# The fullest expert of a top-2 mixture in one pass over 192 token slots

### What is the reference?

```python
logits = (hf @ w_router).astype(jnp.float32) + b_router.astype(jnp.float32)
top_v, top_i = lax.top_k(logits, TOP_K)            # TOP_K = 2
gates = jax.nn.softmax(top_v, axis=-1)
combine = jnp.sum(jax.nn.one_hot(top_i, N_EXPERTS) * gates[..., None], axis=1)
for e in range(N_EXPERTS):                         # 8
    y = swiglu(hf, w_e_gate[e], w_e_up[e], w_e_down[e])   # 1024 -> 3584 -> 1024
    out = out + combine[:, e:e + 1] * y
```

### What was edited?

The expert with the most tokens is taken out of the loop and runs once behind it, with up to 192 slots. Its first 128 slots are treated as in the loop. For the other 64, the high and low parts of the tokens are stacked side by side in one 128-column stationary operand, which is multiplied with the high and with the low part of each weight block (2 matmuls for each term in place of 3). The two halves of the result are the products of the high and of the low part. They are added when gate and up are transposed, by a matmul against an identity stacked twice (`twice`), and for the down product by a copy and an addition at the end. If the fullest expert has more than 192 tokens, it has one job in the loop too. The table of jobs is made with more steps, and the slots of the 64 are found and their rows gathered ahead of the loop. Declarations of tiles and semaphores are left out here.

```diff
@@ -642,8 +687,8 @@
             for j in range(2):
                 sp.dma_start(xs_rows[j * P:(j + 1) * P, :], xs[:, j, :]).then_inc(s_xs, 16)
             sp.wait_ge(routed, 3)
-            last = sp.value_load(n_jobs[0:1, 1:2], min_val=EXPERTS - 1, max_val=MAX_JOBS - 1)
-            with sp.Fori(0, last) as job:
+            jobs = sp.value_load(n_jobs[0:1, 0:1], min_val=MIN_JOBS, max_val=MAX_JOBS)
+            with sp.Fori(0, jobs) as job:
                 e0 = sp.value_load(job_table[0:1, 0, bass.ds(job, 1)], min_val=0, max_val=EXPERTS - 1)
                 for b in range(RAW, EB):
                     sp.wait_ge(lo_ready, job * EB + (b - RAW + 1))
@@ -653,9 +698,10 @@
                     sp.wait_ge(lo_ready, job * EB + (b + EB - RAW + 1))
                     expert_block(e1, b)
 
-            for b in range(RAW, EB + AHEAD):
-                sp.wait_ge(lo_ready, last * EB + (b - RAW + 1))
-                expert_block(EXPERTS - 1, b % EB)
+            e = sp.value_load(job_table[0:1, 0, bass.ds(jobs, 1)], min_val=0, max_val=EXPERTS - 1)
+            for b in range(RAW, EB):
+                sp.wait_ge(lo_ready, jobs * EB + (b - RAW + 1))
+                expert_block(e, b)
             sp.wait_ge(all_written, 1)
 
 
...
 
                 pool.wait_ge(held_step, count)
                 pool.tensor_tensor(held[:, :], spare[:, 0:1], spare[:, 1:2], ALU.add).then_inc(held_step, 1)
 
+            pool.wait_ge(slots_c, 3)
+            pool.indirect_dma_start(xrow_c[:, :], None, xs_rows[:, :], bass.IndirectOffsetOnAxis(slot_from_c[:, 0:1], 0)).then_inc(s_gather_c, 16)
             pool.tensor_tensor(held[:, :], spare[:, 0:1], spare[:, 1:2], ALU.add).then_inc(held_step, 1)
 
...
+
+            pool.wait_ge(y_taken, jobs * 2 + 4)
             pool.wait_ge(s_out, jobs * 16 + 16 * N_OUT)
-            pool.wait_ge(held_step, jobs * 2 + 1)
+            hold_for(jobs * 2 + 1)
+            pool.indirect_dma_start(out[:, :], bass.IndirectOffsetOnAxis(slot_now[:, 0:1], 0), ytok[:, :], None,
+                                    compute_op=ALU.add).then_inc(s_out, 16)
+            pool.wait_ge(y_taken_c, 2)
+            pool.wait_ge(s_out, jobs * 16 + 16 * (N_OUT + 1))
+            hold_for(jobs * 2 + 2)
+            pool.indirect_dma_start(out[:, :], bass.IndirectOffsetOnAxis(slot_to_c[:, 0:1], 0), xrow_c[:, :], None,
+                                    compute_op=ALU.add).then_inc(s_out, 16)
+            pool.wait_ge(s_out, jobs * 16 + 16 * (N_OUT + 2))
+            pool.wait_ge(held_step, jobs * 2 + 3)
             pool.tensor_tensor(held[:, :], spare[:, 0:1], spare[:, 1:2], ALU.add).then_inc(all_written, 1)
 
...
@@ -1092,6 +1156,82 @@
                         down(i - 1)
                 turn_rows()
                 down(FB - 1)
+
+            def more_matmuls(bank, terms, w_h, w_l, first, last):
+
+                n, total = 0, 2 * len(terms)
+                for w in (w_h, w_l):
+                    for x, k, c in terms:
+                        mm = nc.tensor.matmul(bank[:, :], x, w[:, k, c:c + BANK], start=(first and n == 0), stop=(last and n == total - 1))
+                        n += 1
+                return mm
+
+            def product_last(kind, i, bank, bank_c):
+
+                for h in range(2):
+                    b = epos[kind, i, h]
+                    pe.wait_ge(lo_ready, jobs * EB + (b + 1))
+                    parts = weight_rows(w_hi, b), weight_rows(w_lo, b)
+                    ks = range(4 * h, 4 * h + 4)
+                    split_matmuls(bank, [(xg_hi[:, k * P:(k + 1) * P], xg_lo[:, k * P:(k + 1) * P], k - 4 * h, 0) for k in ks],
+                                  *parts, h == 0, h == 1)
+                    if b == 0:
+                        pe.wait_ge(ready_c, 1)
+                    more_matmuls(bank_c, [(xg_c[:, k, :], k - 4 * h, 0) for k in ks], *parts, h == 0, h == 1).then_inc(split_used, 1)
+
+            def turn_last(i):
+
+                pe.wait_ge(hid_done, jobs * FB + (i + 1))
+                for f in range(4):
+                    tr = nc.tensor.transpose(psum[0][:, f * P:(f + 1) * P], ehid[:, f * P:(f + 1) * P], ident[:, :])
+                tr.then_inc(turn_done, 1)
+                pe.wait_ge(gate_taken_c, i + 1)
+                pe.wait_ge(up_taken_c, i + 1)
+                for n, t in enumerate((gate_c, up_c)):
+                    for f in range(4):
+                        c = (4 * n + f) * MORE
+                        mm = nc.tensor.matmul(psum[1][:, c:c + MORE], t[:, f * P:(f + 1) * P], twice[:, :], start=True, stop=True)
+                mm.then_inc(hid_turned_c, 1)
+
+            def down_last(i, h):
+
+                if h == 0:
+                    pe.wait_ge(turn_ready, jobs * FB + (i + 1))
+                    pe.wait_ge(act_ready_c, i + 1)
+                    if i == 0:
+                        pe.wait_ge(y_taken, jobs * 2 + 2)
+                b = epos["d", i, h]
+                pe.wait_ge(lo_ready, jobs * EB + (b + 1))
+                parts = weight_rows(w_hi, b), weight_rows(w_lo, b)
+                first, last = i == 0 and h == 0, i == FB - 1 and h == 1
+                for half in range(2):
+                    mm = split_matmuls(psum[6 + half], [(act_hi[:, i % 2, f * P:(f + 1) * P], act_lo[:, i % 2, f * P:(f + 1) * P], f - 2 * h, half * BANK)
+                                                        for f in range(2 * h, 2 * h + 2)], *parts, first, last)
+                if last:
+                    mm.then_inc(down_done, 1)
+                for half in range(2):
+                    mm = more_matmuls(psum[4 + half], [(act_c[:, i % 2, f, :], f - 2 * h, half * BANK) for f in range(2 * h, 2 * h + 2)],
+                                      *parts, first, last)
+                mm.then_inc(split_used, 1)
+
+            pe.wait_ge(s_gather_c, 16)
+            for k in range(KD):
+                tr = nc.tensor.transpose(psum[3][:, k * MORE:(k + 1) * MORE], xrow_c[0:MORE, k * P:(k + 1) * P], ident[0:MORE, 0:MORE])
+            tr.then_inc(turned_c, 1)
+            pe.wait_ge(x_ready, jobs * 2 + 2)
+            for i in range(FB):
+                if i > 0:
+                    pe.wait_ge(turn_ready, jobs * FB + i)
+                    pe.wait_ge(hid_done_c, i)
+                product_last("g", i, psum[0], psum[1])
+                product_last("u", i, psum[2], psum[3])
+                if i > 0:
+                    down_last(i - 1, 0)
+                turn_last(i)
+                if i > 0:
+                    down_last(i - 1, 1)
+            for h in range(2):
+                down_last(FB - 1, h)
 
 
...
+                    act_e.wait_ge(landed[b % RAW], jobs * (16 * (EB // RAW)) + 16 * (b // RAW + 1))
+                    wait_split_used(act_e, jobs, b - SPLIT)
+                    a_(w_hi[:, b % SPLIT, :], raw[:, b % RAW, :], ACT.Copy).then_inc(hi_ready, 1)
+                    split[0] = b + 1
+
+            act_e.wait_ge(turned_c, 1)
+            a_(xg_c[:, :, 0:MORE], psum[3][:, :].rearrange("p (k t) -> p k t", t=MORE), ACT.Copy).then_inc(high_c, 1)
+            for i in range(FB):
+                end = epos["g", i, 1]
+                high_parts_last(end + 2)
+                wait_split_used(act_e, jobs, end)
+                a_(esilu[:, i % 2, :], psum[0][:, :], ACT.Silu).then_inc(silu_done, 1)
+                a_(gate_c[:, :], psum[1][:, :], ACT.Copy).then_inc(gate_taken_c, 1)
+                high_parts_last(min(epos["u", i, 1] + 3, EB - 1))
+                act_e.wait_ge(turn_done, jobs * FB + (i + 1))
+                a_(act_hi[:, i % 2, :], psum[0][:, :], ACT.Copy).then_inc(turn_high, 1)
+                act_e.wait_ge(hid_turned_c, i + 1)
+                a_(silu_c[:, :, :], psum[1][:, 0:4 * MORE].rearrange("p (f t) -> p f t", t=MORE), ACT.Silu).then_inc(silu_done_c, 1)
+                act_e.wait_ge(hid_done_c, i + 1)
+                a_(act_c[:, i % 2, :, 0:MORE], hid_c[:, :, :], ACT.Copy).then_inc(act_high_c, 1)
+            high_parts_last(EB - 1)
+            act_e.wait_ge(s_out, jobs * 16 + 16 * N_OUT)
+            act_e.wait_ge(slots_ready, jobs * 5 + 5)
+            act_e.wait_ge(down_done, 1)
+            for half in range(2):
+                a_(ytok[:, half * BANK:(half + 1) * BANK], psum[6 + half][:, :], ACT.Copy, scale=gate_now[:, 0:1]).then_inc(y_taken, 1)
+            wait_split_used(act_e, jobs, EB - 1)
+            for half in range(2):
+                a_(y_c[0:MORE, half, :], psum[4 + half][MORE:P, :], ACT.Copy, scale=slot_sums_c[MORE:P, 3:4]).then_inc(y_half_c, 1)
 
 
...
@@ -1690,27 +1868,57 @@
             select(0, 0)
             v.scalar_tensor_tensor(xs[:, 1, :], hacc[:, 1, :], srs[:, 1:2], gbc, ALU.mult, ALU.mult).then_inc(xs_ready, 1)
             low_part(0, 1)
+            steps.settle()
+            steps.did(v.max(most[:, :], counts[:, 1, :]))
+            steps.did(v.tensor_scalar(counts[:, 2, :], counts[:, 0, :], float(P), 1.0, ALU.is_gt, ALU.add))
+            steps.settle()
```

(161 more changed lines are left out.)

1 line of the change is left out of this document (added).

### Where does the old version spend its time?

One profiled execution on the slowest core, in us unless ns is written; L12 is line 12 of the kernel. 1 busy time (PEld: TensorE's weight loads), 2 busy tenths in 40 slices (PEclk: granted clock), 3 DMA queues, 4 the chain that ended last, 5 costly groups with the idle time before them and its releaser, 6 DMA issues.

```text
span 1867.3 us, 26245 instructions
## 1 busy us (share of the span) xinstructions
PE 1782.4 (95%) x9882; PEld 1529.7 (82%) x9882; DVE 1411.1 (76%) x1400; ACT 1148.6 (62%) x1002; POOL 336.5 (18%) x130
## 2 busy tenths in 40 slices
PE   7899989999889988999999999999999999999997
PEld 6788889999878878887887887878878778788785
DVE  7984553550698465888888888888888888888887
ACT  4344443443434443777777777777787777777775
POOL 0224216778022510010100100101001001010010
PEclk9999999999999998999999999999999999999998
DMA  6442334555444336999999999999999999999994
GB/s 218 150 136 91 129 121 158 170 169 183 134 151 135 113 113 259 367 362 355 373 372 355 372 354 370 376 354 365 372 360 373 353 369 371 358 366 368 363 376 176
DMA packets 144253, 514.12 MB, mean 275 GB/s; under 512 B 8208, under 2 KB 81984, under 8 KB 95424
## 3 DMA queue, kind: packets, MB, share of 16 engines
q1 hardware_dynamic: 140208, 498.80, 72.2%
q0 software_dynamic: 3984, 14.45, 2.8%
HBM read 505.34 MB, written 7.88 MB: 275 GB/s over the span
## 4 chain that ended last, share of the span: by engine, by line
PE 60%; ACT 4%; DVE 4%; issue 2%; DMA 0%; ACTq 0%; POOL 0%; POOLq 0%; DVEq 0%
PE bank L1008 52%; PE bank L761 4%; PE bank L1053 1%; ACT w_hi L1272 1%; DVE w_lo L1672 1%; DVE bank L1457 1%; ACT L1280 1%; ACT L1272 1%; ACT ytok L1294 0%; PE bank L1063 0%; ACT w_hi L1107 0%; DVE w_lo L1326 0%; DVE gates L1554 0%; PE bank L1026 0%; DMA out_y<-ytok,slot_now 0%
## 5 line engine op out<-in xcount | busy, mean ns | idle before, releaser
L1672 DVE TENSOR_TENSOR w_lo<-raw,w_hi 128x2048 fp32r<-128x2048 f32 x381 | 869.8, 2290 | 145.6 <-ACT w_hi L1272 143.9
L1272 ACT ACTIVATE w_hi<-raw 128x2048 fp32r<-128x2048 f32 x378 | 724.4, 1919 | 226.4 <-PE bank L1008 226.3
L1008 PE MATMUL bank<-w_hi,xg_hi 128*128 128x512 f32 x1008 | 404.5, 401 | 8.8 <-DVE w_lo L1672 7.7
L1008 PE MATMUL bank<-w_hi,xg_lo 128*128 128x512 f32 x1008 | 398.9, 396 | 0.0
L761 PE MATMUL bank<-hn_hi,w_hi 128*128 128x272 f32 (+1 forms) x1152 | 345.3, 300 | 20.2 <-DVE hn_lo L1350 8.6
L761 PE MATMUL bank<-hn_hi,w_lo 128*128 128x272 f32 (+1 forms) x1152 | 335.8, 291 | 0.0
L761 PE MATMUL bank<-hn_lo,w_hi 128*128 128x272 f32 (+1 forms) x1152 | 335.4, 291 | 0.0
L689 POOL TENSOR_TENSOR w_lo<-raw,w_hi 128x2048 fp32r<-128x2048 f32 (+1 forms) x53 | 241.4, 4570 | 250.4 <-ACT w_hi L1107 250.4
L1008 PE MATMUL bank<-w_lo,xg_hi 128*128 128x512 f32 x1008 | 276.0, 395 | 0.0
L761 PEld LDWEIGHTS bank<-hn_hi,w_hi 128*128 128x128 f32 x1152 | 222.2, 193 | 28.7 <-issue 18.9
L1008 PEld LDWEIGHTS bank<-w_hi,xg_hi 128*128 128x128 f32 x1008 | 189.4, 188 | 58.5 <-DVE w_lo L1672 14.7
(11 more groups left out here) (267 smaller groups left out, 1802.0 us busy)
## 6 DMA issues: line engine op xcount, KB each, us to landing
raw<-in_w_e SPq DMA_DIRECT2D x381, 1024.0 KB, 7.1
raw<-in_w_in SPq DMA_DIRECT2D x42, 1024.0 KB, 5.1
raw<-in_w_ff_gate SPq DMA_DIRECT2D x11, 1024.0 KB, 5.3
raw<-in_w_ff_up SPq DMA_DIRECT2D x11, 1024.0 KB, 5.2
raw<-in_w_ff_down SPq DMA_DIRECT2D x10, 1024.0 KB, 5.0
raw<-in_w_out SPq DMA_DIRECT2D x8, 1024.0 KB, 4.8
raw<-in_w_attn_o SPq DMA_DIRECT2D x4, 1024.0 KB, 4.9
fbm<-f_rows POOLq DMA_DIRECT2D x2, 1088.0 KB, 6.7
```

Of the source, the lines that this page charges most:

```text
L1008: mm = nc.tensor.matmul(bank[:, :], lhs, w[:, k, c:c + BANK], start=(first and n == 0), stop=(last and n == total - 1))
L1272: a_(w_hi[:, b % SPLIT, :], raw[:, b % RAW, :], ACT.Copy).then_inc(hi_ready, 1)
L1672: v.tensor_tensor(w_lo[:, b % SPLIT, :], raw[:, b % RAW, :], w_hi[:, b % SPLIT, :].bitcast(F32), ALU.subtract).then_inc(lo_ready, 1)
```

### What were the times without the change?

| | |
|---|---|
| time, median of 3 runs | 1872.03 us (1868.81 to 1872.62) |
| profiled execution, its time | 1869.08 us |
| profiled execution, span of the trace | 1867.3 us |
| TensorE busy | 1782.4 us (95%) |
| VectorE busy | 1411.1 us (76%) |
| ScalarE busy | 1148.6 us (62%) |
| expert weight blocks loaded | 381 of 1 MB |
| first expert matmul | at 743.39 us |
| from 1020 to 1140 us: TensorE busy | 119.03 of 120.00 us |
| the same stretch: granted clock, share of the DMA engines, rate | 1.00, 0.97, 366 GB/s |

### Faster or slower?

Faster: a run takes 1.2% less time than it did.

The changed kernel took 1848.24 us (median of 4 runs, 1847.03 to 1850.29), the kernel before 1872.32 us (4 runs, 1868.81 to 1873.84). The ratio is 0.9875, with a 95% interval of 0.9858 to 0.9892. The profiled execution of the change took 1847.28 us, with a span of 1845.5 us, 21.8 us less than the span before.

A forecast was written before the change was run, and what follows sets the result against it. TensorE was taken to bound the loop of jobs. 1872 - 36 (last pass for two jobs) + 2 (routing) + 5 (end) + 2 (entering the last pass) = 1845 us, range 1837 to 1854 us.

The forecast's parts named there:

- the other case: Fullest expert above 192 tokens: eight jobs stay in the loop, last pass costs 87 us more than its job, about 1966 us.
- The last pass: Behind the loop: 840 wide matmuls 196.6 us, transposes 4.2 us, small products and narrow transposes 9.6 us, together about 210.5 us.
- the end: After the last matmul: first scatter starts earlier, second waits for its landing and costs another 7 us; plus 5 us.
- 2 us for entering it: Entering the code behind the loop and its first tokens: perhaps 2 us given back.
- The 56 products against the doubled identity: In the last pass on TensorE: with 8 narrow transposes, at no more than 0.15 us each, 9.6 us.
- The longer turn of the hidden values: In the last pass: hides behind the halves of the down product, as TensorE needs 4.7 us per block; no cost.
- The routing: VectorE, job table to first low parts of tokens: longer arithmetic, selections, two register loads, 0.76 us free; about 2 us.
- -36: Saving from two jobs (246.8 us) giving way to one last pass of about 210.5 us: 36 us.

### Why was the prediction right, and where it missed?

The forecast was 1845 us with a range of 1837 to 1854; 1848.24 us were measured. By medians the change saved 24.1 us where 27 us were forecast. The direction, the mechanism and the main amount held, and one assumed condition held too: the fullest expert has at most 192 tokens, for eight passes' worth of blocks were loaded. (For the other case the prediction named 1966 us; its own terms, 1872 + 87 + 2 + 5 + 2, give 1968 us.) The last pass was put 6.5 us too low and the end 2.7 us too high; these two misses partly cancelled, which is luck.

**The main cause: 168 wide matmuls less on the engine that bounds the loop.** An expert with more than 128 tokens took two jobs of 504 matmuls at 0.234 us. The last pass does its 192 slots in 840, because the stacked high and low parts of 64 tokens fill the 128 columns of the stationary operand and need two products in place of three for 128 slots. Two jobs took 247.1 us, the last pass 219.0 us. That the matmuls and not the weights are the price was shown from both sides. With a third product for the extra slots, which brings 1008 matmuls while the weights are still read and split once, the kernel took 1887.84 us: the whole gain was gone, and in the last pass the 168 matmuls cost 39.2 us. With 7/8 of most loads of the ninth job taken out of the kernel before, it took 1869.48 us beside 1869.79 us: nothing, although the DMA engines were 96% busy in the loop.

**The last pass was forecast at 210.5 us, and 2 us for entering it; it took 219.0 us.** This is the larger of the two terms that were mis-sized. The 840 matmuls took 0.2335 us each (20 of them from 1617.41 to 1622.08), 196 us, as forecast. What was off:

- The 56 products against the doubled identity were priced by the transposes, at no more than 0.15 us. They took 0.21 us each (eight of them 1.70 us), 11.9 us in place of 8.4 us. They are true float32 products, and the trace has two weight loads and two matmul records for each. The Trainium skill, page "FP8 and Floating Point Precision", section "TensorE Precision Notes", gives a true FP32 product 4 passes through the array. An estimate by that page: 256 columns, half of a wide matmul, 0.12 us; the trace has 0.21 us, so the passes over the columns alone do not make this price.
- "The longer turn of the hidden values hides behind the halves of the down product" held for six of seven turns and failed for the first, which has no earlier down product to hide behind. TensorE waited 0.9 and 1.9 us there, and 1.3 us for the tokens of the extra slots: 4.1 us. The 1.9 us come from the order on VectorE, where the hidden values of the extra slots stand behind a 2.29 us weight split. With cheap transposes in place of the 56 products that wait grew to 3.2 us, and the last pass got 5.3 us shorter (the kernel 4.2 us), not 9.
- After these waits the granted clock of TensorE fell. The windows of the changed kernel, with the clock in the third column from the end:

```profile
1632.00:1637.00 5.00, 2.62 (x20) 2.28 (x20) 4.22 (x5) 2.58 (x4) 0.00 (x0) 1.00 0.57 211
1637.00:1638.00 1.00, 0.98 (x4) 0.86 (x5) 0.43 (x1) 0.23 (x1) 0.00 (x0) 0.95 0.95 172
1638.00:1639.00 1.00, 1.00 (x3) 0.73 (x3) 0.00 (x0) 0.00 (x0) 0.00 (x0) 0.50 0.90 377
...
1640.00:1641.00 1.00, 1.00 (x4) 0.81 (x3) 0.00 (x0) 0.00 (x0) 0.00 (x0) 0.50 0.18 74
1641.00:1642.00 1.00, 1.00 (x5) 0.78 (x5) 0.00 (x0) 0.00 (x0) 0.00 (x0) 0.85 0.00 0
1642.00:1650.00 8.00, 8.00 (x36) 6.45 (x35) 2.29 (x1) 3.73 (x4) 0.00 (x0) 1.00 0.11 28
```

From 1632 to 1637 TensorE was busy for 2.62 of 5 us; then 0.50 was granted, the 1.2 GHz level, and within the window from 1641 on 1.00 again, the 2.4 GHz level. The block that fell in it took 6.30 us (1637.02 to 1643.32) in place of 4.67 us: 1.6 us. The Trainium skill, page "TensorE: Matmul & The Clock Gate", section "What's actually happening", lists a throttled state of 1.2 GHz and a full one of 2.4 GHz. The trace agrees: these windows show 0.50 or 1.00 but where a change falls inside one.

The 219.0 us are made up so: 196.1 us of wide matmuls, 11.9 us of products against the doubled identity, 4.1 us of waits, 1.6 us of lower clock, and 5.3 us left for the transposes and the changes from one kind of product to another.

**The routing was forecast at +2 us and cost 1.2 us** (mask to first expert matmul, 12.9 and 14.1 us). The longer arithmetic ran while ScalarE still waited for the turned tokens; what showed was the 1.85 us of register loads and the selections ahead of the low parts. That it stayed below 2 us is in part luck: the 32 products that gather the first job's tokens took 5.26 us in place of 6.42 us. The granted clock rose from 0.50 to 1.00 between 740 and 741 us in both traces, and in the change these products had started 1.7 us later, so fewer of them ran at the lower clock.

**A cost that the prediction did not name: a lower clock at the start of the first job.** The kernel before, then the changed kernel:

```profile
741.00:747.00 6.00, 4.85 (x27) 4.08 (x27) 4.37 (x6) 2.47 (x4) 0.00 (x0) 1.00 0.48 178
747.00:750.00 3.00, 3.00 (x14) 2.44 (x13) 2.73 (x2) 2.97 (x3) 0.00 (x0) 1.00 0.88 306
```

```profile
741.00:747.00 6.00, 3.06 (x24) 2.81 (x23) 3.94 (x18) 2.22 (x4) 0.00 (x0) 1.00 0.28 74
747.00:750.00 3.00, 3.00 (x9) 2.33 (x8) 3.00 (x2) 0.00 (x0) 0.00 (x0) 0.50 0.50 208
```

With the longer routing TensorE was busy for 3.06 us of the 6 us from 741 on, where it had been busy for 4.85 us. Then 0.50 was granted, and the first block took 4.4 us (746.29 to 750.73) in place of 2.9 us (743.39 to 746.30). This is 1.5 us and more than covers the 1.1 us by which the seven jobs are longer. All four traces with the new routing show 3.4 us of this clock there, and the two with the old routing none; no run tested the cause by itself.

**The end was forecast at +5 us and cost 2.3 us** (13.7 and 16.0 us from the end of the last matmul). This is the other mis-sized term. The prediction took the start of the scaling, 1855.45, for the end of TensorE's work and so counted 9 us up to the landing. TensorE had ended at 1853.60, and ScalarE first made the high part of a block that no job uses, for 1.9 us. The last pass loads nothing ahead, so nothing stands before its scaling. The forecast let the first scatter start some 2 us before TensorE ends. Only its scaling did (1827.69); the scatter was issued 0.4 us after the last matmul (1829.89), against 4.5 us after it in the kernel before: 4.0 us gained. The second scatter waits for the first to land and follows it by 6.7 us; with it left out the kernel took 1841.67 us, 6.6 us less, where 7 us were forecast.

**Not in the forecast:** the stretch ahead of the experts took 1.7 us more, but traces of one and the same code differ there by as much, see below.

In the spans the terms read: forecast -36 + 2 + 5 + 2 = -27 us; measured -28.1 for the last pass with its entry, +1.2 for the routing, +1.1 in the seven jobs, +2.3 at the end and +1.7 ahead of the experts, together -21.8 us.

### What carries over to other kernels?

- When a loop shows two engines near 100% (here TensorE 99% and the DMA engines 96%), look at which of them is waited for. TensorE waited 6.7 us in 900 us for split weights; cutting the loads then changed nothing, and taking matmuls out did.
- A stationary operand with few used columns cost as much as a full one: the nine jobs of the kernel before issued their scatters 123.5 us apart, though one of them had at most 64 tokens in its 128 slots. Filling the free columns with the second part of a split operand took a third of the products of the extra tokens away. The adding of the two halves afterwards was not free: 11.9 us, against 39 us won.
- Look for the true end of the bounding engine's work before you price a tail. Here 1.9 us of it was the split of a block that nobody used.
- Price an instruction by start to start of its neighbours, not by its busy time, and by rows of the same kind: a float32 product of 64 columns took 0.21 us, a transpose of 64 columns 0.08 us.

### What did the runs show of the hardware that was not expected?

The changed kernel was later before it reached the routing and the experts; ahead of them the change only builds a wider counting row and the doubled identity. The granted clock in the windows 700 to 704 and 704 to 708 us, around the output projection of the second layer, is in the kernel before:

```profile
700.00:704.00 4.00, 4.00 (x21) 4.00 (x22) 2.77 (x3) 1.83 (x2) 0.00 (x0) 0.57 0.01 4
704.00:708.00 4.00, 4.00 (x37) 4.00 (x35) 0.70 (x2) 1.92 (x1) 0.00 (x0) 1.00 0.53 209
```

and in the changed kernel:

```profile
700.00:704.00 4.00, 3.88 (x17) 3.58 (x18) 2.65 (x6) 2.22 (x2) 0.00 (x0) 0.50 0.00 0
704.00:708.00 4.00, 4.00 (x28) 4.00 (x27) 1.60 (x2) 0.91 (x1) 0.00 (x0) 0.74 0.40 133
```

With the half level at 0.50, the windows from 694 to 712 us add up to 3.4 us of it in the kernel before and 6.8 us in the change. The kernel before with cut loads also has 3.4 us, and the three variants of the change have 6.8 or 6.9 us. Between the last high-with-high matmul on the attention's result (694.4 and 694.5 us) and that of the output projection (721.9 and 723.6 us) the change takes 1.6 us more. The instructions of this stretch are the same in both programs, and no run was made to find why the low stretch is twice as long: its cause is open. The 1.7 us can't be put down to the change. The mask was there at 730.5 us in the kernel before and at 731.6 us with cut loads, which is the same code up to that point, and at 732.2, 733.2, 734.0 and 735.0 us in the change and its three variants, which are the same code up to there as well.
